# Six up-projections of the MLP placed between the last attention turns of mixer A

## The edit

Once tiles 0 to 3 of the MLP's input (columns 0 to 511) have been transposed, and 2400 ns have passed by the clock with which ORDER is planned, a turn of the eighth head that has no projection left also gets one up-projection of the first quarter of the first token group; for columns 512 to 1023 the same holds from tile 7 on. Six up-projections per mixer-A layer come to stand before the last attention turn. They use the two PSUM banks of the fill pieces (6 and 7) and are left out of their old places. Their relu isn't done by ScalarE: VectorE takes the maximum with zero from PSUM to an f32 buffer and then the square, both in an item "RS" that stands 700 ns of planned time behind the up-projection. The squared activations of the first token group go to a part of ARENA that head 6 has left (address 0), the normalised tiles of the MLP to other addresses, and ScalarE waits for some earlier readers of those addresses ahead of the first square sum.

```diff
@@ -216,6 +216,7 @@
 T_LANDS = 4500
 OW_AFTER = 6000
 NFIN = 4
+UP_AFTER = 2400
 
 
 def turns_of_A():
@@ -243,6 +244,7 @@
         self.big, self.small, self.sums, self.chain = deque(), [], deque(), []
         self.ready, self.fin, self.sum_credit = {}, 0, 0.0
         self.at, self.pairs = {}, []
+        self.ups, self.up_from = [[("up", li, 0, 0, fcc, m) for fcc in range(8)] for m in range(2)], [None, None]
 
     def extend(self, pieces):
         self.big.extend(pieces)
@@ -351,6 +353,18 @@
             self.sum_half()
             return True
         return False
+
+    def early_up(self):
+        order = self.order
+        for m in (0, 1):
+            if self.up_from[m] is None and ("NT", ("M", self.li, 0), 4 * m + 3) in order.done:
+                self.up_from[m] = order.clk + UP_AFTER
+        for m in (1, 0):
+            if self.up_from[m] is not None and self.up_from[m] <= order.clk and len(self.ups[m]) > (len(self.ups[0]) if m else 0):
+                up = self.ups[m].pop(0)
+                order.put(up, 8 * mm_ns(512))
+                order.later(700, ("RS",) + up[1:])
+                return
 
     def finished(self, h, gi):
         order, li, fin = self.order, self.li, self.fin
@@ -450,6 +464,8 @@
             credit -= ns
             force = False
         st.slot()
+        if k < K and not st.big:
+            st.early_up()
         for i, n in enumerate(prev):
             order.need_if(("near", li, n))
             order.put(("pv", li, n), 2 * 57 * step_ns(n))
@@ -477,6 +493,8 @@
         for fq in range(4):
             for fcc in range(8):
                 for m, (m0, m1) in enumerate(MOV[tg]):
+                    if ("up", li, tg, fq, fcc, m) in order.done:
+                        continue
                     if fq == 0 and fcc == 0:
                         for t in range(m0 // 128, (m1 + 127) // 128):
                             order.need(("NT", ("M", li, tg), t))
@@ -694,13 +712,17 @@
     FREE_BANK.update({("bKV", _li, 2): 2, ("bKV", _li, 3): 3})
 
 
+ATTENTION_ENDS = {li: max(i for i, it in enumerate(ORDER) if it[0] == "pv" and it[1] == li) for li in (0, 2)}
+EARLY_UPS = [it for i, it in enumerate(ORDER) if it[0] == "up" and it[1] in ATTENTION_ENDS and i < ATTENTION_ENDS[it[1]]]
+
+
 def banks_of(items):
     out, up, dn, held, touched = {}, 0, 0, 0, {6: -1, 7: -1}
     for i, it in enumerate(items):
         kind = it[0]
         if kind in ("Q", "KV"):
             keys = [it[0:4]]
-        elif kind in ("O", "bKV", "bKT", "bKC", "bQ") or kind in ("KC", "KT") and it[2] == 0 or kind == "NT" and it[1] == ("N", 0):
+        elif kind in ("O", "bKV", "bKT", "bKC", "bQ") or kind in ("KC", "KT") and it[2] == 0 or kind == "NT" and it[1] == ("N", 0) or it in EARLY_UPS:
             keys = [it]
         elif kind == "bO":
             keys = [it + (dh,) for dh in sum_halves(it[2] if kind == "bO" else it[3])]
@@ -828,6 +850,7 @@
     assert 2 * USZ <= A_PT and A_STG + 3 * 2048 <= ARENA_BYTES
     assert USZ % 32 == 0 and A_PT % 32 == 0 and A_OT % 32 == 0
     M_AT = 17096
+    HN_EARLY = (A_OT + 4 * NTOK, A_OT + 4 * NTOK + 2048, A_OT + 4 * NTOK + 4096, A_STG + 4096)
     M_REL = 34504
     assert M_AT + 8 * 1088 * 2 <= M_REL
     BKTW = NTOK + 128
@@ -854,7 +877,9 @@
         return HT[:, c, c0:c1]
 
     def hn_ap(ph, i, t):
-        base = {("N", 0): A_OT + 4 * NTOK, ("N", 2): A_OT + 2 * NTOK, ("M", 0, 0): 0, ("M", 0, 1): 0, ("M", 2, 0): 0, ("M", 2, 1): 0}.get(ph, N_HN)
+        if ph[0] == "M" and ph[1] % 2 == 0:
+            return bf(HN_EARLY[i], 1024 if t < 16 else 512)
+        base = {("N", 0): A_OT + 4 * NTOK, ("N", 2): A_OT + 2 * NTOK}.get(ph, N_HN)
         return bf(base + i * 2048, 1024 if t < 16 else 512)
 
     def junk_ap(ph, t):
@@ -901,11 +926,13 @@
     def PS2(b0, nk, c0, c1):
         return PSALL[0:nk, b0 * 512:b0 * 512 + 1024].rearrange("p (s c) -> p s c", s=2)[:, :, c0:c1]
 
-    def AT_ap(fcc, c0, c1):
+    def AT_ap(li, tg, fcc, c0, c1):
+        if li % 2 == 0 and tg == 0:
+            return bf(2 * (fcc * 1024 + c0), c1 - c0)
         return bf(M_AT + 2 * (fcc * 1088 + c0), c1 - c0)
 
     def rel_ap(i, w):
-        return f32(M_REL + i * 2048, w)
+        return f32(M_REL + i * 2048 if i < 3 else A_STG + (i - 3) * 2048, w)
 
     def BKT_ap(kp, s, c0, c1):
         return bf(B_KT + 2 * (kp * BKTW + c0), c1 - c0, 64 * s, 64 * s + 64)
...
@@ -1354,7 +1382,7 @@
                     m = pe.matmul(PS[bank][:, 0:m1 - m0], ring_w(w, 256)[:, c, (fcc % 2) * 128:(fcc % 2) * 128 + 128],
                                   hT_ap(c, m0, m1), start=(c == 0), stop=(c == 7))
                 m.then_inc(t_up.sem, t_up.up((li, tg, fq, fcc, m_i)))
-                empties[bank] = (a_relu, (li, tg, fq, fcc, m_i))
+                empties[bank] = (v_act if it in EARLY_UPS else a_relu, (li, tg, fq, fcc, m_i))
             else:
                 t = it[4]
                 R = rows(t)
...
@@ -1445,6 +1474,19 @@
                 if ph[0] == "F" and t == 0:
                     key = [key for key in NT_SEQ[NT:] if HN_SLOT[key] == 0][-1]
                     act.wait_ge(d_hn[0].sem, d_hn[0][key])
+                if ph[0] == "M" and ph[1] % 2 == 0 and ph[1:] not in begun:
+                    begun.add(ph[1:])
+                    act.wait_ge(t_fill.sem, t_fill[(ph[1], "O", 2, OT_ORDER[-1], 1)])
+                    act.wait_ge(p_cast.sem, p_cast[(ph[1], "V", 7, 8)])
+                    act.wait_ge(d_kc.sem, d_kc[(ph[1], 7)])
+                    act.wait_ge(d_kv[2].sem, d_kv[2][(ph[1], "last")])
+                    for sg in range(3):
+                        act.wait_ge(d_kt[sg].sem, d_kt[sg][(ph[1], "last")])
+                if ph[0] == "N" and ph[1] % 2 == 1 and ph not in begun:
+                    begun.add(ph)
+                    for s in range(NHN):
+                        key = [key for key in NT_SEQ[NT:HN_AT[(ph, t)]] if HN_SLOT[key] == s][-1]
+                        act.wait_ge(d_hn[s].sem, d_hn[s][key])
                 if squares:
                     act.wait_ge(a_sq.sem, squares)
                 act.activation(out=junk_ap(ph, t), in_=x_of(t), func=AF.Square, accum_out=stats[:, t:t + 1]).then_inc(
@@ -1544,6 +1586,8 @@
             elif kind == "up":
                 _, li, tg, fq, fcc, m_i = it
                 m0, m1 = MOV[tg][m_i]
+                if it in EARLY_UPS:
+                    continue
                 act.wait_ge(t_up.sem, t_up[it[1:]])
                 if relus >= 3:
                     act.wait_ge(v_act.sem, v_act[("n", relus - 3)])
...
@@ -1825,11 +1869,28 @@
                 if fcc == 0 and m_i == 0 and (tg, fq) != (0, 0):
                     ptg, pfq = (tg, fq - 1) if fq else (0, 3)
                     dve.wait_ge(t_down.sem, t_down[(li, ptg, pfq, TG[ptg][-1], 1)])
+                if it in EARLY_UPS:
+                    continue
                 dve.wait_ge(a_relu.sem, a_relu[it[1:]])
                 rel = rel_ap(relus % 3, m1 - m0)
-                dve.tensor_tensor(AT_ap(fcc, m0 - c0, m1 - c0), rel, rel, ALU.mult).then_inc(v_act.sem, v_act.up(it[1:]))
+                dve.tensor_tensor(AT_ap(li, tg, fcc, m0 - c0, m1 - c0), rel, rel, ALU.mult).then_inc(v_act.sem, v_act.up(it[1:]))
                 v_act.now[("n", relus)] = v_act.n
                 relus += 1
+            elif kind == "RS":
+                _, li, tg, fq, fcc, m_i = it
+                m0, m1 = MOV[tg][m_i]
+                ps = PS[BANK[("up",) + it[1:]]][:, 0:m1 - m0]
+                dve.wait_ge(t_up.sem, t_up[it[1:]])
+                if (fcc, m_i) == (0, 0):
+                    dve.wait_ge(p_cast.sem, p_cast[(li, "V", 7, 8)])
+                    for sg in range(2):
+                        dve.wait_ge(d_kv[sg].sem, d_kv[sg][(li, "last")])
+                rel = rel_ap(3 + early % 2, m1 - m0)
+                early += 1
+                dve.tensor_scalar(rel, ps, 0.0, None, ALU.max).then_inc(v_rel.sem, v_rel.up(it[1:]))
+                dve.wait_ge(v_rel.sem, v_rel[it[1:]])
+                dve.tensor_tensor(AT_ap(li, tg, fcc, m0 - TG[tg][0] * 128, m1 - TG[tg][0] * 128), rel, rel, ALU.mult).then_inc(
+                    v_act.sem, v_act.up(it[1:]))
             elif kind == "dn":
                 _, li, tg, fq, t = it
                 for dh in sum_halves(t):
...
```

More of the change, by code:

```diff
@@ L984, in _build @@
     v_ow = signal("v_ow")
+    v_rel = signal("v_rel")
     p_cast = signal("p_cast")
@@ L1369, in mlp_tile @@
                         for half in range(2):
-                            m = pe.matmul(PS[bank][64 * half:64 * half + 64, :], AT_ap(fcc, lc, lc + 64), ring_o(w, fcc % 2, half),
+                            m = pe.matmul(PS[bank][64 * half:64 * half + 64, :], AT_ap(li, tg, fcc, lc, lc + 64), ring_o(w, fcc % 2, half),
                                           start=(fcc == 0), stop=(fcc == 7), skip_group_check=True)
@@ L1386, in mlp_tile @@
                             pe.wait_ge(v_act.sem, v_act[(li, tg, fq, 7, lastm)])
```

(6 more changed lines are left out.)

## What the kernel has to compute

```python
def diff_attn_core(q, k, v, bias, mask, lam):
    s = jnp.einsum('bqhmd,bkhmd->bhmqk', q, k, preferred_element_type=jnp.float32) * (A_DK ** -0.5)
    s = s + jnp.transpose(bias, (2, 3, 0, 1))[None]
    if mask is not None:
        s = jnp.where(mask, s, NEG)
    p = jax.nn.softmax(s, axis=-1)
    a = p[:, :, 0] - lam * p[:, :, 1]
    return jnp.einsum('bhqk,bkhe->bqhe', a.astype(v.dtype), v)

def diff_out(o, subln_g, w_o, lam_init):
    B, S = o.shape[:2]
    o = rms_norm(o, subln_g) * (1.0 - lam_init)
    return o.reshape(B, S, A_V) @ w_o

def sq_relu_mlp(h, w_up, w_down):
    return jnp.square(jax.nn.relu(h @ w_up)) @ w_down

def run_trunk(x, ...):
    for i in range(DEPTH):                       # DEPTH = 4
        h = rms_norm(x, norm_mix_g[i])
        ...                                      # even i: mixer A (8 heads, 2 maps of 64), odd i: mixer B
        x = x + o
        x = x + sq_relu_mlp(rms_norm(x, norm_mlp_g[i]), mlp_w_up[i], mlp_w_down[i])
    return rms_norm(x, final_norm_g), ...        # D_MODEL = 1024, D_FF = 4096
```

## Baseline

| | value |
|---|---|
| median of three executions | 3456.05 us (3397.51 to 3647.12) |
| profiled execution, its own time | 3395.05 us |
| span of its slowest core | 3394.0 us |
| spans of all cores | 3385.6 to 3394.0 us |
| mean granted TensorE clock | 0.992 to 0.994 |
| TensorE (PE) busy | 3202.3 us, 94% |
| VectorE (DVE) busy | 1773.0 us, 52% |
| ScalarE (ACT) busy | 1460.9 us, 43% |
| up-projection matmuls (L1354), mean of one | 341 ns |
| add of an O half from PSUM to X on VectorE (L1561), mean | 689 ns |
| square of the MLP on VectorE (L1830), mean | 599 ns |
| relu of the MLP on ScalarE (L1550), mean | 522 ns |
| chain that ended last | PE 85%, issue 4%, DVE 4%, ACT 3%, DMA 3% |

### Profiler output for the unedited kernel

The page is one execution under the profiler, slowest core; times in us unless marked ns, Lnnn a source line. Parts: engine busy times, 40 slices in busy tenths (PEclk is TensorE's granted clock), DMA queues, the critical chain, the costliest instruction groups (busy, mean ns, idle before and its releaser), DMA issues.

```text
span 3394.0 us, 73476 instructions; the slowest of 8 cores (3385.6 to 3394.0 us)
## 1 busy us (share of the span) xinstructions
PE 3202.3 (94%) x24063; PEld 1766.4 (52%) x24434; DVE 1773.0 (52%) x3415; ACT 1460.9 (43%) x2787; POOL 790.3 (23%) x1392
## 2 busy tenths in 40 slices
PE   5899997999998999999999999889999989999999
PEld 4666664444444554444457666544444455444444
DVE  5455666545346664354454655664444556534444
ACT  4566667313124762131247666652221267412212
POOL 2555544111110001111135555521111100011110
PEclk9999999999999999999999999999999999999999
DMA  7655454769365338483686556446675542755653
GB/s 165 95 83 91 79 82 65 91 79 119 52 92 78 43 52 112 57 117 52 88 109 96 82 82 93 75 72 82 93 92 80 74 63 40 99 70 92 108 79 91
DMA packets 565388, 285.53 MB, mean 84 GB/s; under 512 B 304378, under 2 KB 522468, under 8 KB 565028
## 3 DMA queue, kind: packets, MB, share of 16 engines
q0 software_dynamic: 275648, 173.24, 40.4%
q1 hardware_dynamic: 289380, 107.57, 16.5%
HBM read 360.10 MB, written 43.78 MB: 119 GB/s over the span
## 4 chain that ended last, share of the span: by engine, by line
PE 85%; issue 4%; DVE 4%; ACT 3%; DMA 3%; SPq 0%; POOL 0%; DVEq 0%; ACTq 0%; POOLq 0%
PE ps L1354 26%; PE ps L1387 25%; PE ps L1187 6%; PE ps L1142 6%; PE ps L1112 4%; PE ps L1337 3%; PE ps L1317 3%; PE ps L1159 3%; PE ps L1222 3%; PE ps L1268 2%; ACT ARENA L1493 1%; DVE ARENA L1690 1%; PE ps L1246 1%; DMA RING<-mlp_w_down 1%; PE ps L1281 1%
## 5 line engine op out<-in xcount | busy, mean ns | idle before, releaser
L1354 PE MATMUL ps<-HT,RING 128*128 128x512 bf16 (+1 forms) x5022 | 915.1, 341 | 6.7 <-issue 2.0
L1561 DVE TENSOR_TENSOR X<-ps,X 128x512 f32<-128x512 f32 x832 | 569.2, 689 | 638.4 <-PE ps L1387 461.5
L1387 PE MATMUL ps<-RING,ARENA 128*128 128x512 bf16 x4008 | 885.2, 379 | 6.9 <-DMA RING<-mlp_w_down 2.0
L1550 ACT ACTIVATE ARENA<-ps 128x512 f32<-128x512 f32 (+1 forms) x640 | 320.7, 522 | 1250.5 <-PE ps L1354 1238.6
L1354 PEld LDWEIGHTS ps<-HT,RING 128*128 128x128 bf16 x5120 | 431.2, 98 | 490.3 <-issue 7.0
L1387 PEld LDWEIGHTS ps<-RING,ARENA 128*128 128x128 bf16 x4096 | 399.6, 98 | 482.7 <-issue 5.0
L1830 DVE TENSOR_TENSOR ARENA<-ARENA 128x512 bf16<-128x512 f32 (+1 forms) x640 | 372.1, 599 | 526.6 <-ACT ARENA L1550 526.3
L1493 ACT ACTIVATE ARENA<-ps 128x1024 bf16<-128x1024 f32 (+2 forms) x608 | 554.2, 961 | 146.2 <-PE ps L1112 144.5
L1850 POOL DMA_DIRECT2D RING<-mlp_w_up x128 | 113.0, 885 | 1278.8 <-PE ps L1387 431.1
L1142 PE MATMUL ps<-ARENA 128*128 128x129 bf16 x4640 | 328.6, 220 | 18.7 <-DVE ARENA L1690 14.3
L1142 PEld LDWEIGHTS ps<-ARENA 128*128 128x128 bf16 x4640 | 287.6, 98 | 73.1 <-issue 40.8
(11 more groups left out here) (119 smaller groups left out, 2569.1 us busy)
## 6 DMA issues: line engine op xcount, KB each, us to landing
RING<-mlp_w_up POOLq DMA_DIRECT2D x128, 512.0 KB, 9.6
RING<-mlp_w_down POOLq DMA_DIRECT2D x128, 512.0 KB, 15.3
a_k_prompt<-ARENA SPq DMA_DIRECT2D x128, 128.0 KB, 2.0
a_v_prompt<-ARENA SPq DMA_DIRECT2D x128, 128.0 KB, 2.1
RING<-a_w_qkv POOLq DMA_DIRECT2D x48, 256.0 KB, 7.3
RING<-b_w_qkv POOLq DMA_DIRECT2D x18, 512.0 KB, 8.1
X<-x_prompt SPq DMA_DIRECT2D x16, 512.0 KB, 8.8
y_prompt<-ARENA SPq DMA_DIRECT2D x16, 512.0 KB, 2.7
```

The lines of the kernel that those rows point to most:

```text
L1354: m = pe.matmul(PS[bank][:, 0:m1 - m0], ring_w(w, 256)[:, c, (fcc % 2) * 128:(fcc % 2) * 128 + 128], hT_ap(c, m0, m1), start=(c == 0), sto ...
L1387: m = pe.matmul(PS[bank][0:R, :], AT_ap(fcc, lc, lc + R), ring_o(w, fcc % 2, dh), start=(fcc == 0), stop=(fcc == 7))
L1550: act.activation(out=rel_ap(relus % 3, m1 - m0), in_=PS[BANK[it]][:, 0:m1 - m0], func=AF.Relu).then_inc(a_relu.sem, a_relu.up(it[1:]))
L1561: return dve.tensor_tensor(X[0:R, t, dh * 512:dh * 512 + 512], PS[bank][0:R, :], X[0:R, t, dh * 512:dh * 512 + 512], ALU.add)
```

## Forecast, written ahead of the run

No engine alone was taken to bound mixer A's end; TensorE bounds the up-projections after it. Gains of 3.5 us per layer, 7 us for two, off 3395 gave about 3388; predicted 3389 us, range 3374 to 3455.

## On the chip

Run time stayed within half a per cent, up by 0.32%.

| | before | after |
|---|---|---|
| median of 21 executions | 3396.99 us | 3489.51 us |
| lowest of them | 3391.66 us | 3400.84 us |
| ratio after to before, 95% interval | | 1.0032, 1.0017 to 1.0047 |
| profiled execution: slowest core's span | 3394.0 us | 3404.1 us |
| mean span of the eight cores | 3389.6 us | 3395.4 us |

By the ratio the change makes the kernel 0.32% slower, 11 us of 3397 (0.0032 x 3397). In the profile the mean of the cores is 5.8 us longer and the slowest core 10.1 us.

A forecast was written before the change was run, and what follows sets the result against it.

The forecast's parts named there:

- the earlier down-projections are worth nothing by themselves: In the MLP of layers 0 and 2, starting down-projections earlier was counted as no gain, like ScalarE's lost relus.
- The MLP gets shorter by 11 us per layer: Six up-projections, 11 us of TensorE per layer, leave the MLP stretch that TensorE bounds for one where it idles.
- The attention tail grows by 7.5 us: End of mixer A, layers 0 and 2: the tail lengthens only by moved work not fitting TensorE's idle time.
- the first three pieces win 0.4 us each: Early pieces in the tail, VectorE nearly full: 1.8 us of TensorE against 1.3 us of added VectorE work.
- the last three 0.8 each: Later pieces in the tail, where VectorE has room: about 0.8 us won by each.
- The sum: Gains of the six pieces, 3.5 us per layer, 7 us for two, taken from 3395: about 3388 us.
- The strongest way to the other side: RS in VectorE's order delays bias products and O adds, TensorE stalls; tail grows 14 us per layer, 3401 us; no own chance.
- The range: Whole kernel: 3374 to 3455 us, upper side wide because earlier executions scattered between 3397 and 3647 us.

## Afterwards

### Why the prediction was wrong

The forecast was 7 us faster; the kernel became 0.32% slower, some 11 us. Two causes make that up. In the mean of the cores, 7 us of gain were forecast and 5.8 us were lost. By the stretches of the traces, the attention tail took about 9.6 us of the difference: the gain of 7 and 2.6 more (1.3 per layer, 54.8 us and the 0.4 us of a moved output half against 53.9). A late weight load, the larger part of the slowdown itself, added about 3.6.

- **The larger part of the slowdown: a weight load issued too late.** The prediction held that the earlier down-projections are worth nothing by themselves. That step failed: they cost. With six up-projections gone from the MLP's start, ten pieces instead of sixteen stand between the last attention turn and the first down-projections, and the output projection's last half, placed at most one per piece, slid behind that 28 us block. It kept a ring slot, so the second up-weight load of the next quarter was issued at the end of the block instead of at its start. TensorE needs those weights 7.3 us after the block (four up-projections, 6.9 us, and the O half, 0.4 us); they landed 6.1 to 6.3 us after it on half of the cores and 9.2 to 11.5 us on the other half, which so waited 2.1 to 4.4 us. The stretch from the first to the second down-projection block grew from 55.3 to 57.5 us in both layers. That is 4.4 us; 0.8 of it is the O half itself, which left the first quarter, and 3.6 is loss, of the 5.8 us by which the mean core span grew. That late half alone, put into the kernel before, made the stretch 57.6 us, the mean span over several executions 3.5 us and the slowest core of the profile 5.7 us longer, ratio 1.0014 (1.0002 to 1.0025). Taken out of the changed kernel alone, the stretch was 55.6 us and the ratio went from 1.0032 (1.0017 to 1.0047) to 1.0013 (1.0002 to 1.0024), a step that the intervals do not set clear of noise.
- **The MLP gets shorter by 11 us per layer: right.** The time from the last V product to the first down-projection went from 31.3 to 20.1 us.
- **The attention tail grows by 7.5 us (11 moved in, 3.5 absorbed): wrong, it grew by 12.1.** From the V product ahead of the first moved piece to the last one it took 22.6 us before and 34.7 after. So this tail and the first quarter of the MLP together went from 53.9 to 54.8 us where 50.4 was forecast, and the 3.5 us per layer never came. The failed step is that the first three pieces win 0.4 us each, 1.2 us per layer, and the last three 0.8 each, 2.4 us. With the last three alone moved, the two stretches took 52.9 us: they won 1.0. With the first three added, and the last O half ahead of the down-projections as in that kernel, they took 55.6: the first three lost 2.7. TensorE's idle time in the tail was to fall from 6 us to about 3; it was 7.3, with waits of 5.0 us that had not existed.
- **What stands behind those waits.** The sum charged VectorE for the time of two passes, 1.3 us per piece, and not for where they stand. An up-projection sits in one of the two PSUM banks that the O halves use, and the bank comes back only after relu and square, in VectorE's order behind tile scalings. One up-projection done near 2234.4 us gave its bank back at 2238.5. TensorE runs its list in order, so scores and V products behind the waiting O half stood too, and ScalarE was busy 1.94 us of 10. In the changed kernel with the last O half put back ahead of the down-projections, moving the relu to ScalarE took the 5.0 us away (2.4 us of other waits came instead); idle time fell from 7.4 to 5.0 us and the tail from 35.0 to 32.6 us. With only the last three early the tail was 27.2 us, and with their relu on ScalarE too 26.0 us. That last kernel is at 51.7 us for tail and quarter, 2.2 us below the kernel before: nearly the 2.4 us forecast for these three. Its mean core span over several executions is 5.0 us shorter than that of the kernel before; for the slowest core the ratio is 0.9989 (0.9975 to 1.0002), not clear of noise.
- **The clock took a little.** In the changed tail TensorE was granted half its clock for 2.3 to 2.8 us in the mean of the cores, and for none of it before, which costs at most half of that, 1.4 us per layer. Where the clock did not fall in it, the tail took 33.7 to 33.9 us, elsewhere 34.7 to 35.5; with 33.9 the two stretches are at 54.0 us, still no gain over 53.9. Part of this is a shift in time: such falls also come in the 6 us ahead of the tail, and there or in the tail they were found at 7 of 16 places (eight cores, two layers) before and at all 16 after. The Trainium skill, "TensorE: Matmul & The Clock Gate", section "Part 1: The HAM clock gate", says that "the default state is throttled, and activity releases the throttle"; the trace agrees in part: the up-projection of 3.25 us follows waits of 2.34 and 0.78 us, but on core 0 waits of 2.18 and 0.77 us were followed by one of 1.89 us, at the full clock.
- **The strongest way to the other side had half of it.** It named the RS (relu and square) in VectorE's order and 14 us of growth per layer (12.1 measured), through bias products and O adds; the new wait went through the banks instead, and that its 3401 us came near the measured 3404.1 of the slowest core was luck, owed to the weight load that it didn't have.
- **The range.** The 3455 us at its top was meant for the scatter of executions and was set too low for it: 9 of the 21 executions of the kernel before and 11 of the 21 of the changed kernel took more than 3455 us, up to 3973.04. The median of the changed kernel, 3489.51 us, fell among these and that of the kernel before did not; with 9 and 11 of 21 nothing shows that the change did this. The cost of the change is the 0.32%.
- **Side effects: none, as forecast by leaving them out.** With no up-projection moved and the new addresses and waits kept, tail and quarter were 53.9 us and the ratio 0.9997 (0.9986 to 1.0008).

What stays open: in the four kernels that have early up-projections and the last O half ahead of the block, the waits for weights between the second and the fourth down-projection block of layer 0 are 1.6 to 2.1 us in the mean of the cores, against 0.8 us in the kernel before and 0.3 us with none early; no run looked for the reason. Nor was it settled what the X adds, the wait that remains in the tail, would allow with another place for the tile scalings.

### What to carry to other kernels

Work moved into another engine's idle time must be priced by what it holds while it waits, a PSUM bank or a buffer slot, and by its place in the queue of the engine that frees it, not by that engine's busy time. When pieces are taken out of a stage, look at what was spread over them: here an unrelated half slipped behind a 28 us block and delayed a load.

### What the runs showed of the hardware that was not expected

- Of each pair of neighbouring cores (0 and 1, 2 and 3, 4 and 5, 6 and 7) only the later one waits for weights after the first block. In the changed kernel the first 512 KB load of the burst landed 5.6 to 5.7 us after its issue on cores 1, 3, 4 and 7, and 8.6 to 11.0 us after it on cores 0, 2, 5 and 6, which came to that place 2.8 to 7.2 us behind their partners, each counted from its own first instruction. The kernel before had the same split, 5.5 to 5.9 us on cores 1, 3, 5 and 7 and 8.9 to 10.5 us on the others, without a wait at that place. With the late half alone in the kernel before, the waiting cores were 1, 2, 4 and 6, again one of each pair and the later one. That points to the two loading through something shared, which no run tested, and no trace here shows that the two cores of a pair load at the same time. A wait met by one core of each pair counts in full in a metric of the slowest core.
- A wait of TensorE can cost more than itself: after 3.36 us of waiting for the load at 656.85 us, 8 matmuls took 3.57 us instead of 1.89, at a granted clock of 0.50, and the block-to-block stretch of that core was 62.2 us, 6.9 us over 55.3. It does not always: in the kernel before with the late half, the 54 matmuls after a wait of 2.38 us took 11.81 us, 0.22 us each, the full speed.
